# Cross attention of a decoder trunk: seven buffers for cache rows, later requests for expert chunks, attention weights turned between the key rows

### What is the reference?

```python
# D_MODEL 1024, SEQ 256 prompt tokens + 8 sample tokens, DEPTH 2, X_HEADS 4, X_HEAD_DIM 256, MEM_LEN 256
def cross_attn(h, mk, mv, wq, wo):
    bsz, seq, _ = h.shape
    q = (h @ wq).reshape(bsz, seq, X_HEADS, X_HEAD_DIM).astype(F32)
    s = jnp.einsum('blhd,bmhd->bhlm', q, mk.astype(F32)) * (X_HEAD_DIM ** -0.5)
    p = jax.nn.softmax(s, axis=-1)
    o = jnp.einsum('bhlm,bmhd->blhd', p, mv.astype(F32)).reshape(bsz, seq, X_HEADS * X_HEAD_DIM)
    return o.astype(h.dtype) @ wo

def trunk(x, ...):                       # run for the prompt and for the 8 samples
    for l in range(DEPTH):
        x = x + mixer_l(rmsnorm(x, p['norm_mix'][l]))       # even: SSD + retention, odd: pooling + convolution
        x = x + cross_attn(rmsnorm(x, p['norm_cross'][l]), mem_k[l], mem_v[l], p['xattn_q'][l], p['xattn_o'][l])
        h = rmsnorm(x, p['norm_ffn'][l])
        x = x + (swiglu(h, ...) if l % 2 == 0 else moe(h, ...))   # moe: top 2 of 8 experts
```

### What does the change do?

There are seven buffers for cache rows in place of five, the two new ones in the last 4,096 columns of the arena, where the first two expert chunks land later. The buffer is chosen by the row's number within its layer. In layer 1 five rows are requested as early as before, and two more once the stores of the odd mixer, its group products and its variance are through. The first ten expert chunks are all requested when the last value row has been multiplied, where before two came after the mixer, one after the scores, two after the value projections and five at this point. The turn of the prompt's softmax weights stands behind the sixth spread, and ScalarE copies it out. Of the four quarters of the samples' sums, ScalarE copies two and VectorE two.

```diff
--- before.py
+++ after.py
@@ -47,7 +47,8 @@
 BANKS = 6
 SUMS = 6
 FT, ET = FF // P, FE // P
-KV_SLOTS = RING - TRUNK_RING
+KV_RING = RING - TRUNK_RING
+KV_SLOTS = KV_RING + 2
 
 
 PA = dict(mix=0, cross=16, ffn=32, mem=48, final=64, gnorm=72, scw=80)
@@ -225,7 +226,8 @@
             r += [("qb", l, b, j) for j in range(2)]
             if b % 2 and (l == 0 or b >= 4):
                 r += [(f"xv{l}", b // 2, 0), (f"xv{l}", b // 2, 1)]
-        r += [("PT", l, lt, hp) for lt in range(2) for hp in range(2)]
+            if b == 5:
+                r += [("PT", l, lt, hp) for lt in range(2) for hp in range(2)]
         r += [("sT", l)] + [("ao", l, t) for t in range(KT)]
         r += [("pT", l), ("aoT", l)] + lin_x(f"xo{l}", FFN_NORM[l])
         return r
@@ -408,7 +410,8 @@
         Ps = R.take(2 * P)
         Zp = R.take(2 * XH, NB * NB)
         aor = qstok
-        kv = X[:, 0:KV_SLOTS * 2 * DM].rearrange("p (s m d) -> p s m d", s=KV_SLOTS, m=2)
+        kv = [X[:, i * 2 * DM:(i + 1) * 2 * DM].rearrange("p (m d) -> p m d", m=2) for i in range(KV_RING)]
+        kv += [view(arena_n - (2 - i) * 2 * DM, 2, DM) for i in range(2)]
 
         R = Region()
         hid = R.take(FT, T)
@@ -508,9 +511,9 @@
 
         def kv_in(eng, l, n):
 
-            i = 2 * NB * l + n
-            eng.wait_ge(sem(f"kv_in{i % KV_SLOTS}"), 16 * (i // KV_SLOTS + 1))
-            return kv[:, i % KV_SLOTS, :, :]
+            i = n % KV_SLOTS
+            eng.wait_ge(sem(f"kv_in{i}"), 16 * (l * len(range(i, 2 * NB, KV_SLOTS)) + n // KV_SLOTS + 1))
+            return kv[i]
 
         def even_stored(eng):
 
@@ -598,17 +601,8 @@
                 pick = slice(m, m + 1) if isinstance(m, int) else bass.ds(m, 1)
                 sp.dma_start(xe[0:CAP, :], xg_slots[:, pick, :].rearrange("s n d -> s (n d)")).then_inc(sem("rows_in"), 16)
 
-            full(sp, ("wout1", KT - 1))
-            sp.wait_ge(sem("odd_out"), 64)
-            for j in range(2):
-                expert_load(0, j, j)
-            full(sp, ("S", 1, 1, 1))
-            expert_load(0, 2, 2)
-            full(sp, ("xv1", 3, 1))
-            for j in range(3, 5):
-                expert_load(0, j, j)
             sp.wait_ge(sem("aos_done"), 2)
-            for j in range(5, 10):
+            for j in range(10):
                 expert_load(0, j, j)
             for j in range(TRUNK_RING):
                 slot_left(sp, last_in_slot[j])
@@ -768,9 +762,9 @@
 
             def kvload(l, n):
 
-                i = 2 * NB * l + n
+                i = n % KV_SLOTS
                 src = caches[n // NB][l, n % NB].rearrange("(m p) h d -> p m (h d)", p=P)
-                pool.dma_start(kv[:, i % KV_SLOTS, :, :], src).then_inc(sem(f"kv_in{i % KV_SLOTS}"), 16)
+                pool.dma_start(kv[i], src).then_inc(sem(f"kv_in{i}"), 16)
 
             def memory_k_out(l):
                 taken(pool, (f"xk{l}", 3, 1))
@@ -796,7 +790,7 @@
 
             taken(pool, ("xo0", KT - 1))
             memload()
-            for n in range(KV_SLOTS):
+            for n in range(KV_RING):
                 kvload(1, n)
             load(st_pool[0:120, :], w["state_pool"][0].rearrange("b s c -> (b s) c"), "ost_in")
             for j in range(2):
@@ -818,6 +812,11 @@
                              (conv_p[0, 0], tok2[0:30, :]), (conv_s[0, :, CK - 2, :], tok2[30:38, :])):
                 pool.dma_start(dst, src).then_inc(sem("odd_out"), 16)
             memory_k_out(1)
+            pool.wait_ge(sem("odd_out"), 64)
+            taken(pool, ("pw", OT - 1))
+            taken(pool, ("var",))
+            for n in range(KV_RING, KV_SLOTS):
+                kvload(1, n)
             more_kv(1)
             taken(pool, ("xo1", KT - 1))
             pool.wait_ge(sem("kst"), 32)
@@ -1237,16 +1236,17 @@
                         end(("qb", l, b, j), mm(o, picked_row(r, b), qstok[32 * r:32 * r + NB, j * 512:(j + 1) * 512], start=True, stop=True))
                     if b % 2 and (l == 0 or b >= 4):
                         tokmajor(f"xv{l}", [b - 1, b])
-                n = 0
-                for lt in range(2):
-                    for hp in range(2):
-                        o = begin(("PT", l, lt, hp))
-                        n += 1
-                        pe.wait_ge(sem("p_ready"), 4 * l + n)
-                        for q in range(2):
-                            for m in range(2):
-                                ins = tr(o[:, (2 * q + m) * P:(2 * q + m + 1) * P], Pr[:, 2 * lt + hp, q, m * P:(m + 1) * P], ident)
-                        end(("PT", l, lt, hp), ins)
+                    if b == 5:
+                        n = 0
+                        for lt in range(2):
+                            for hp in range(2):
+                                o = begin(("PT", l, lt, hp))
+                                n += 1
+                                pe.wait_ge(sem("p_ready"), 4 * l + n)
+                                for q in range(2):
+                                    for m in range(2):
+                                        ins = tr(o[:, (2 * q + m) * P:(2 * q + m + 1) * P], Pr[:, 2 * lt + hp, q, m * P:(m + 1) * P], ident)
+                                end(("PT", l, lt, hp), ins)
                 o = begin(("sT", l))
                 taken(pe, ("qb", l, NB - 1, 1))
                 for m in range(2):
@@ -1277,7 +1277,7 @@
                                      skip_group_check=True)
                     ins.then_inc(sem("v_used") if b < NB - 1 else sem("aos_done"), 1)
                 o = begin(("aoT", l))
-                end(("aoT", l), rows_turned(o, aor, NB, 3 + l))
+                end(("aoT", l), rows_turned(o, aor, NB, 4 + 2 * l))
                 taken(pe, ("aoT", l))
                 for t in range(KT):
                     taken(pe, ("ao", l, t))
@@ -1563,9 +1563,9 @@
                     af(etot, tot[:, 1, :], ACT.Exp).then_inc(sem("etot_ready"), 1)
                 gate_out("z", 2 * s)
 
-            def sums_out(dst, n, width):
-
-                for j in range(4):
+            def sums_out(dst, n, width, parts=range(4)):
+
+                for j in parts:
                     ins = af(dst[0:n, j * width:(j + 1) * width], psum[32 * j:32 * j + n, SUMS, 0:width], ACT.Copy)
                 ins.then_inc(sem("sums_out"), 1)
 
@@ -1623,7 +1623,16 @@
                             ins = af(Pr[:, 2 * lt + hp, q, :], bank(key)[:, q * ML:(q + 1) * ML], ACT.Exp, scale=1.0 / 16,
                                      bias=nmx[:, c:c + 1], accum_out=rsum[:, c:c + 1])
                         free(key, ins)
-                memory_out(f"xv{l}", Vt, range(8) if l == 0 else range(4, 8))
+                memory_out(f"xv{l}", Vt, range(6) if l == 0 else range(4, 6))
+                for lt in range(2):
+                    for hp in range(2):
+                        key = ("PT", l, lt, hp)
+                        full(act, key)
+                        for q in range(2):
+                            ins = af(PTt[:, 2 * hp + q, :, lt * P:(lt + 1) * P],
+                                     bank(key)[:, q * 256:(q + 1) * 256].rearrange("p (m i) -> p m i", m=2), ACT.Copy)
+                        free(key, ins)
+                memory_out(f"xv{l}", Vt, range(6, 8))
                 act.wait_ge(sem("smx_ready"), l + 1)
                 free(("sT", l), af(Ps[0:32, :], bank(("sT", l))[0:32, 0:ML], ACT.Exp, scale=1.0 / 16, bias=nms, accum_out=rss))
                 for t in range(KT):
@@ -1631,7 +1640,7 @@
                     full(act, key)
                     free(key, af(oT[:, t, 0:NP], bank(key)[:, 0:NP], ACT.Copy))
                 act.wait_ge(sem("aos_done"), l + 1)
-                sums_out(aor, NB, 256)
+                sums_out(aor, NB, 256, range(2))
 
             norm(MEM_NORM[0], ML)
             gains("wout0", "cross", 0)
@@ -2127,14 +2136,6 @@
                                 ins = v.tensor_tensor_reduce(kh, kh, bank(key)[:, q * 256:(q + 1) * 256], 1.0, 0.0, ALU.mult, ALU.add,
                                                              sS[:, m, b * XH + h:b * XH + h + 1])
                         free(key, ins)
-                for lt in range(2):
-                    for hp in range(2):
-                        key = ("PT", l, lt, hp)
-                        full(dve, key)
-                        for q in range(2):
-                            ins = v.tensor_copy(PTt[:, 2 * hp + q, :, lt * P:(lt + 1) * P],
-                                                bank(key)[:, q * 256:(q + 1) * 256].rearrange("p (m i) -> p m i", m=2))
-                        free(key, ins)
                 key = ("sT", l)
                 full(dve, key)
                 step(v.tensor_reduce(nms, bank(key)[0:32, 0:ML], AX, ALU.max))
@@ -2147,6 +2148,10 @@
                     ins = v.tensor_copy(Zp[:, m * XH:(m + 1) * XH, 0:NB * NB:NB + 1],
                                         bank(("pT", l))[:, m * 32:(m + 1) * 32].rearrange("p (b h) -> p h b", h=XH))
                 free(("pT", l), ins)
```

(4 more changed lines are left out.)

### What did one profiled run look like?

The page is one execution under the profiler, slowest core; times in us unless marked ns, Lnnn a source line. Parts: engine busy times, 40 slices in busy tenths (PEclk is TensorE's granted clock), DMA queues, the critical chain, the costliest instruction groups (busy, mean ns, idle before and its releaser), DMA issues.

```text
span 1558.9 us, 22150 instructions
## 1 busy us (share of the span) xinstructions
PE 1447.7 (93%) x9354; PEld 1003.0 (64%) x9354; DVE 469.1 (30%) x1300; ACT 206.3 (13%) x430; POOL 126.1 (8%) x156
## 2 busy tenths in 40 slices
PE   7999999999998999999997899849999999999991
PEld 5887677788776888878886776634444444444440
DVE  3345656520352211141397336120000000000003
ACT  2121112101211100000112221120000000000001
POOL 3003414300010200000000001020000000000001
PEclk9998889999998999999999998879999999999996
DMA  9743644645483994434443358736999999999962
GB/s 280 220 149 95 167 105 146 234 151 173 147 324 134 335 388 154 142 108 156 155 142 119 125 192 299 264 137 245 385 396 380 387 402 356 373 391 352 399 245 94
DMA packets 184056, 368.26 MB, mean 236 GB/s; under 512 B 8419, under 2 KB 117243, under 8 KB 183808
## 3 DMA queue, kind: packets, MB, share of 16 engines
q1 hardware_dynamic: 162600, 292.47, 52.7%
q0 software_dynamic: 19264, 71.23, 13.2%
q10 hardware_dynamic: 2096, 3.15, 0.6%
HBM read 339.13 MB, written 28.49 MB: 236 GB/s over the span
## 4 chain that ended last, share of the span: by engine, by line
PE 87%; DVE 7%; DMA 3%; issue 2%; POOL 1%; ACT 1%; SPq 0%; ACTq 0%; POOLq 0%; DVEq 0%
PE psum L886 32%; PE psum L1426 13%; PE psum L1298 10%; PE psum L1432 6%; PE psum L1465 6%; PE psum L1195 5%; PE psum L1471 3%; DVE arena L2198 2%; DMA ring<-in_cache_mem_v_dram 1%; PE psum L1237 1%; PE psum L1262 1%; PE psum L1229 1%; PE psum L911 1%; DMA expert_rows<-arena 1%; PE psum L1443 1%
## 5 line engine op out<-in xcount | busy, mean ns | idle before, releaser
L886 PE MATMUL psum<-hT,ring 128*128 128x264 f32 x1168 | 276.2, 399 | 1.1 <-ACT hT L1508 1.1
L886 PEld LDWEIGHTS psum<-hT,ring 128*128 128x128 f32 x1168 | 228.1, 196 | 49.1 <-issue 6.9
L886 PE MATMUL psum<-arena,ring 128*128 128x264 f32 x992 | 229.2, 395 | 9.3 <-ACT arena L1669 5.0
L886 PEld LDWEIGHTS psum<-arena,ring 128*128 128x128 f32 x992 | 192.9, 195 | 44.1 <-ACT arena L1669 5.4
L1298 PE MATMUL psum<-hT,ring 128*128 128x264 f32 x704 | 157.0, 386 | 0.0
L1298 PEld LDWEIGHTS psum<-hT,ring 128*128 128x128 f32 x704 | 133.8, 190 | 22.9
L1426 PE MATMUL psum<-ring,arena 128*64 128x384 f32 (+1 forms) x704 | 137.2, 541 | 0.0
L1195 PE MATMUL psum<-ring,arena 128*128 128x256 f32 x512 | 115.9, 388 | 0.0
L1195 PEld LDWEIGHTS psum<-ring,arena 128*128 128x128 f32 x512 | 99.2, 195 | 19.3 <-issue 5.3
L1791 DVE TENSOR_TENSOR arena<-psum,rstd 128x264 f32<-128x264 f32 (+3 forms) x117 | 43.8, 393 | 214.4 <-PE psum L1298 118.8
L1426 PEld LDWEIGHTS psum<-ring,arena 128*64 128x64 f32 x704 | 49.1, 137 | 79.9 <-issue 79.9
(11 more groups left out here) (432 smaller groups left out, 1227.4 us busy)
## 6 DMA issues: line engine op xcount, KB each, us to landing
ring<-in_moe_w_dram SPq DMA_DIRECT2D x72, 1024.0 KB, 17.2
arena<-in_moe_w_dram SPq DMA_DIRECT2D x40, 1024.0 KB, 15.0
ring<-in_moe_w_dram SPq DMA_DIRECT2D x44, 768.0 KB, 16.3
ring<-in_ffn_w_dram SPq DMA_DIRECT2D x30, 1024.0 KB, 5.4
ring<-in_w_in_even_dram SPq DMA_DIRECT2D x22, 1024.0 KB, 5.9
ring<-in_cache_mem_k_dram POOLq DMA_DIRECT2D x16, 1024.0 KB, 8.2
ring<-in_cache_mem_v_dram POOLq DMA_DIRECT2D x16, 1024.0 KB, 6.4
arena<-in_moe_w_dram SPq DMA_DIRECT2D x20, 768.0 KB, 17.3
```

The source lines that it names most:

```text
L886: ins = mm(outs_[m][0:mw, 0:T], wv[:, k, m * mw:(m + 1) * mw], rhs(base + k), start=(base + k == 0), stop=(kc == len(chunks) - 1 and k == ...
```

### How long did it take before?

| what | value |
|---|---|
| median of 3 runs | 1556.95 us (1556.41 to 1562.45) |
| the profiled execution | 1560.83 us, span 1558.9 us |
| TensorE matmul busy | 1447.7 us (93%) |
| VectorE, ScalarE busy | 469.1 us (30%), 206.3 us (13%) |
| HBM over the span | 236 GB/s |
| mean granted TensorE clock | 0.951 |
| share of the chain that ended last: TensorE, VectorE, DMA | 87%, 7%, 3% |
| of it, loads of cached value rows | 1% |

### What happened to the run time?

Run time went down by 1.1%.

| | before | after |
|---|---|---|
| median of 4 runs | 1558.49 us (1556.41 to 1562.45) | 1542.38 us (1539.11 to 1546.29) |
| the profiled execution | 1560.83 us, span 1558.9 us | 1544.6 us, span 1542.8 us |
| mean granted TensorE clock | 0.951 | 0.956 |
| TensorE matmul busy | 1447.7 us | 1440.0 us |

The ratio is 0.9892, with a 95% interval from 0.9865 to 0.9919: 16 us less, where 14 us were forecast.

What follows compares the result with a forecast made beforehand. TensorE was taken to be held up at three points in each cross-attention layer. Gains of 7.3 + 8.9 = 16 us, plus 1 for the clock, less 3 charged, gave 14 off 1557: 1543 us, between 1535 and 1551.

Steps and rivals of the forecast that it cites:

- The value rows: Value stage, each cross-attention layer: the last row takes the first late row's place, 12.1 - 7.0 = 5.1 us gained per layer.
- The early turn of the softmax weights: Cross attention: softmax weights turned before the last two key rows end, gaining about 1.4 us in layer 0, nearly 3 in layer 1.
- VectorE sets the pace in layer 1: Key rows of layer 1: VectorE, not TensorE, limits the pace, so the early turn wins nearly 3 us there.
- Sharing the four quarters: After the value rows: two engines copy out the quarters in place of ScalarE alone, gaining 0.8 us each time.
- The later requests for expert chunks: End of value stage: five more chunks requested, up to 14 us of traffic, mostly hidden under the output projection; 3 us charged.
- that rival: Value stage, layer 1: later expert requests free the DMA queues, shortening it by 3 us or more; no chance given.
- The clock: TensorE: fewer gaps may lift its clock a little, gaining 1 us.

### Why was the prediction right, and where terms of it were off?

**The main cause is the two added buffers.** With five buffers and everything else of the change the kernel took 1561.5 us against 1561.1 us before, a ratio of 1.0004 (0.9995 to 1.0014). With the seven buffers and only the later requests that they need, it was 0.9928 (0.9911 to 0.9945), 11 us less. With six, and everything else of the change, it was 0.9932. In the trace, three value rows per layer had to wait until a buffer had been multiplied; now one has. From the start of the first row to the end of the last it was 14.0 and 14.3 us in the two layers, and is 7.9 and 8.4 us. That is 12.1 of the 16.1 us between the two profiled executions.

**The value rows: right in mechanism, 1 us a layer too small.** The forecast said that the last row takes the place of the first of the three late ones, 7.0 us after the start in place of 12.1, a gain of 5.1 us per layer. It begins 6.8 us after the start in layer 0 and 7.3 us in layer 1 (966.92 - 959.66). The gain is 6.2 and 5.9 us, since the last row's multiplications also fell from 1.9 and 1.8 to 1.05 us: TensorE had dropped from 2.4 to 1.2 GHz (granted clock 0.50) around the wait for the first late row, 2.5 us in layer 0 and 2.9 us in layer 1, and with rows in time it keeps 2.4 GHz through the stage. The slow multiplications of the two late rows ahead of it cost nothing, as TensorE waited 0.6 to 0.9 us for the next transfer behind each.

The Trainium skill, "DMA: Bandwidth & Descriptors", section "Anatomy of one DMA — SWDGE (gpsimd) path", fits a GpSimd-issued transfer as 2.0 us plus its bytes at 436 GB/s, which makes 4.4 us for a row of 1 MB (an estimate from that page). The trace shows 5.2 and 5.8 us for the last rows and no 1 MB cache row under 5.2 us, so the measurement stands above it.

**The early turn of the softmax weights: near in layer 0, more than double the truth in layer 1.** Forecast were 1.4 us and nearly 3 us; putting the turns back alone cost 1.2 us and 1.1 us in these stretches. The step that failed is that VectorE sets the pace in layer 1. It does so for the first key rows, but from the sixth spread on TensorE itself is the chain there, as in layer 0. Layer 1, pieces of the chain that ended last (start us, us, what), before and after:

```profile
952.45 7.10 PE psum L1195 x32
...
960.03 2.75 DVE arena L2135 x8
```

```profile
941.41 1.75 PE psum L1248 x16
...
944.27 7.12 PE psum L1194 x32
951.41 0.39 ACT arena L1599
```

From the end of the last projection of values (the pieces of 7.1 us) to the first prompt output it was 3.5 us and is 0.4 us. But the turns now take 1.75 us of the chain ahead of that projection, so 1.2 us are left. What was won is TensorE's wait for VectorE's last copies, 1.5 us, less the 0.25 us that it now waits for ScalarE; the rest of the copy's 2.75 us on the chain had run beside the transposes themselves.

**Sharing the four quarters: right.** 0.8 us a layer was forecast; with ScalarE copying all four again, the stretch around it was 0.7 us longer in both layers.

**The later requests for expert chunks: right in sign, too dear.** 3 us were charged for the router, whose weights were taken to wait behind the expert chunks. TensorE's wait there went from 8.33 to 9.27 us, and the whole stretch from the output projection to the first expert rows grew by 1.1 us. The later requests alone gave 1.0008 (0.9997 to 1.0019), 1.2 us or nothing. The forecast read the whole wait as a matter of the backlog. In both kernels 2.89 us of it pass before GpSimd has requested the last of the three loads waited for, and the rest is the time that this load of 512 KB, the gains of the final norm, takes to land: 5.3 us before, 6.3 us after, and 5.5 to 6.2 us in the six other kernels run. Only that part could grow. Most of the added chunks moved under the output projection (409 GB/s in it in place of 248), though the queues were not empty at its end: the DMA still moved 360 GB/s in the 4.6 us behind it. The router does not use these gains, so it need not wait for them; a kernel that requests it apart was not run. Neither did the free queues speed the value rows up: that rival asked for 3 us or more in layer 1, and alone the later requests moved the first late row by 0.3 us.

**The clock: sized at 1 us, and it carried more.** In the changed kernel's trace the output projection of layer 0 runs at 2.4 GHz throughout and takes 28.75 us; before it was 30.69 us at a granted clock of 0.94, 1.9 us more. Together with the last value row (0.84 us) and the small turn ahead of the projection (0.99 us before, 0.63 us after), the clock gave some 3.1 us in that layer. In layer 1 the projection takes 30.4 us in both kernels. The Trainium skill, "TensorE: Matmul & The Clock Gate", Part 1, says that the clock has two levels only and follows how busy TensorE has been. The trace agrees: before, behind the wait of 2.5 us the granted clock is 0.50 from 470 to 482 us, and 1.00 again from 484 to 510 us, where TensorE works without a break; in the changed kernel, which waits 0.54 us for a value row, it is 1.00 in both.

The sum: 14 us forecast, 16.1 us measured in the medians and in the spans. By terms, in us of gain: value rows 12.1 for 10.2, turns 2.4 for 4.4, quarters 1.3 for 1.6, clock of the small turn and the projection in layer 0 2.3 for 1, router -1.1 for -3, and -0.8 for which the forecast had no term (start and experts, 0.3 and 0.5 us longer). The errors of value rows and turns cancel, which is luck; the rest of the difference is the router's charge and the clock. That the forecast time of 1543 us lies within 1 us of the measured 1542.4 is luck too: it was reckoned from 1557 us, and the kernel before measured 1558.5 us beside the changed one.

### What carries over to other kernels?

Count how many transfers of a series can only be requested inside the stage that uses them: each one that a further buffer moved ahead of the stage saved 2.4 to 3.4 us of it here, the transfer and in some cases clock with it. Before charging a copy at its full length on the chain, look at what the bottleneck engine would do instead: here it had work of its own beside the copy. Before charging a wait to a backlog, look at when its last load was requested and which load that is. Small savings were worth nothing here beside a wait that stayed, and seem worth something once it was gone, so test a part both with and without the main one.

### What did the runs show that was not expected?

The parts do not seem to add. The early turns and shared quarters shorten their own stretches by 2.6 us with five buffers and 3.8 us with seven. With five buffers they change nothing in the time (1.0004 against 1.0008 without them). With seven they take the ratio from 0.9928 to 0.9892, 5.6 us; the intervals of these two overlap slightly (0.9911 to 0.9945 and 0.9865 to 0.9919), and between the two profiled executions it is 3.5 us. The traces place a part of it in the clock. With five buffers and the copies moved, the two output projections took 31.6 and 31.5 us, 1.0 us more each than with the copies as before. With seven buffers, the projection of layer 0 took 28.75 us with both parts, and 30.27 us at a granted clock of 0.94 when either was put back or both were missing.

Two stretches of layer 0, 470 to 482 and 484 to 510 us (from:to, us, busy us and instructions of TensorE, its weight loads, VectorE, ScalarE and GpSimd, then the granted clock, the DMA share and GB/s). The kernel before:

```profile
470.00:482.00 12.00, 8.37 (x55) 4.08 (x48) 0.23 (x1) 1.50 (x4) 0.00 (x0) 0.50 0.27 109
484.00:510.00 26.00, 26.00 (x118) 22.21 (x117) 8.78 (x21) 3.60 (x7) 0.00 (x0) 1.00 0.39 121
```

The changed kernel, the first of these:

```profile
470.00:482.00 12.00, 11.63 (x57) 9.98 (x58) 2.39 (x6) 1.03 (x2) 0.00 (x0) 1.00 0.19 61
```

The changed kernel with ScalarE copying all four quarters, the same:

```profile
470.00:482.00 12.00, 11.54 (x49) 9.57 (x50) 2.39 (x6) 1.03 (x2) 0.00 (x0) 0.86 0.04 10
```

Before, the clock is at its low level throughout 470 to 482 us, though the waits for value rows lay before 474.2 us, and back by 484 us. In the changed kernel it never falls there. With the quarters on one engine TensorE stands still 1.75 us ahead of the small turn in place of 1.07 us, and the clock falls for part of the projection. But that pause is not the whole cause. The small turn with the quarters on one engine, and with the weights turned behind the spreads:

```profile
470.14 0.63 PE L1012 MATMUL psum<-cbase,arena 8*128 8x8 f32 x8 [1.75 <-ACT arena L1569]
472.44 0.63 PE L1011 MATMUL psum<-cbase,arena 8*128 8x8 f32 x8 [1.07 <-DVE arena L2150]
```

In the second of them TensorE pauses 1.07 us, as in the changed kernel, and the projection still takes 30.27 us at 0.94. What keeps the clock up in the changed kernel stays open. These are one profile each, and whether every execution behaves so was not tested; the runs of the changed kernel spread over 7 us, with mean clocks from 0.956 to 0.961.
